# Half of the first U chunks requested from ScalarE's DMA queue instead of SyncE's

**Profiler page.** One profiled execution on the slowest core, in us unless ns is written; L12 is line 12 of the kernel. 1 busy time (PEld: TensorE's weight loads), 2 busy tenths in 40 slices (PEclk: granted clock), 3 DMA queues, 4 the chain that ended last, 5 costly groups with the idle time before them and its releaser, 6 DMA issues.

```text
span 903.8 us, 17705 instructions
## 1 busy us (share of the span) xinstructions
PE 864.4 (96%) x6626; PEld 818.3 (91%) x6626; DVE 542.6 (60%) x1072; ACT 281.2 (31%) x683; POOL 259.1 (29%) x242
## 2 busy tenths in 40 slices
PE   3999998998999999998999999999999999999995
PEld 1888995697989999998999999999999999999994
DVE  4566144774489989994644888886343344333447
ACT  4454335846332111121216888870000000000002
POOL 0020001401352233337441333456223222232220
PEclk8999999999999999999999999999999999999998
DMA  9986553043486799999999999999999999999992
GB/s 369 403 327 239 190 228 142 1 187 133 147 305 163 260 412 410 409 410 379 409 409 410 383 326 332 323 328 381 409 410 408 410 409 408 409 409 409 409 409 109
DMA packets 74558, 294.28 MB, mean 326 GB/s; under 512 B 9218, under 2 KB 9346, under 8 KB 67972
## 3 DMA queue, kind: packets, MB, share of 16 engines
q1 hardware_dynamic: 37444, 161.24, 46.3%
q0 software_dynamic: 28416, 100.78, 29.7%
q10 hardware_dynamic: 8640, 31.46, 8.7%
HBM read 290.73 MB, written 1.05 MB: 323 GB/s over the span
## 4 chain that ended last, share of the span: by engine, by line
PE 50%; DMA 33%; DVE 8%; ACT 3%; issue 3%; POOL 2%; SPq 1%; DVEq 0%; ACTq 0%
PE bank L975 27%; DMA A<-in_peer_v,row_expert 26%; PE bank L984 4%; DMA stage<-in_peer_u_t 4%; PE bank L676 4%; PE bank L677 4%; PE bank L678 4%; DVE sum L1545 3%; DMA A<-in_ada_w 2%; DMA A<-in_w_q 1%; PE bank L696 1%; DVE ring_low L1444 1%; PE bank L772 1%; PE bank L713 1%; POOL A L1827 1%
## 5 line engine op out<-in xcount | busy, mean ns | idle before, releaser
L975 PE MATMUL bank<-A,stage 128*128 128x160 f32 x2048 | 291.6, 301 | 5.6 <-issue 3.4
L975 PEld LDWEIGHTS bank<-A,stage 128*128 128x128 f32 x2048 | 281.6, 191 | 9.9 <-issue 9.7
L1031 PE MATMUL bank<-A,stage 128*128 128x160 f32 x2048 | 278.4, 299 | 0.0
L1031 PEld LDWEIGHTS bank<-A,stage 128*128 128x128 f32 x2048 | 278.2, 190 | 0.0
L1545 DVE SCALAR_TENSOR_TENSOR sum<-A,row_gate,sum 128x1024 f32<-128x1024 f32 x81 | 104.0, 1285 | 131.8 <-DMA A<-in_peer_v,row_expert 128.8
L1843 POOL DMA_INDIRECT A<-in_peer_v,row_expert x84 | 82.8, 986 | 166.1 <-DVE sum L1545 149.1
L1843 POOL DMA_INDIRECT A<-in_peer_u,row_expert x80 | 84.0, 1050 | 131.6 <-DVE row_dot L1532 121.9
L1532 DVE CUSTOM_DVE_ANT_0 A<-A 128x1024 f32<-128x1024 f32 x80 | 97.6, 1221 | 35.9 <-DMA A<-in_peer_u,row_expert 31.8
L1319 ACT ACTIVATE A<-bank 128x480 f32<-128x480 f32 x1 | 0.6, 572 | 276.3 <-PE bank L1031 276.3
L1251 ACT ACTIVATE A<-bank 128x160 f32 (+1 forms) x88 | 26.5, 303 | 160.7 <-PE bank L975 130.5
L678 PE MATMUL bank<-h_hi,ring_low 128*128 128x256 f32 x240 | 68.4, 285 | 0.0
(11 more groups left out here) (259 smaller groups left out, 1215.8 us busy)
## 6 DMA issues: line engine op xcount, KB each, us to landing
stage<-in_peer_u_t SPq DMA_DIRECT2D x128, 512.0 KB
stage<-in_peer_v SPq DMA_DIRECT2D x68, 512.0 KB
stage<-in_peer_v ACTq DMA_DIRECT2D x60, 512.0 KB
A<-in_ada_w SPq DMA_DIRECT2D x14, 1024.0 KB, 7.2
A<-in_w_in SPq DMA_DIRECT2D x11, 1024.0 KB, 7.0
stage<-in_ada_w SPq DMA_DIRECT2D x10, 1024.0 KB, 7.8
A<-in_w_q SPq DMA_DIRECT2D x8, 1024.0 KB, 5.5
A<-in_w_out SPq DMA_DIRECT2D x4, 1024.0 KB, 5.7
```

The costliest lines, as they stand in the source:

```text
L975: mm = pe.matmul(o, stage[j][:, k * P:(k + 1) * P], H2[:, k, 0:ND], start=(k == 0), stop=(k == KD - 1))
L1031: mm = pe.matmul(bank[b][:, n * ND:(n + 1) * ND], stage[c % SLOTS][:, m * P:(m + 1) * P], A3[:, c, :], start=(c == 0 and n == 0), stop=(c ...
```

**Timings so far.**

- median of 3 runs: 901.78 us (900.37 to 904.67)
- the profiled execution, its own time: 905.62 us
- its span: 903.8 us
- busy: PE / DVE / ACT / POOL: 864.4 / 542.6 / 281.2 / 259.1 us
- U chunks on PE (L975), 2048 matmuls: 291.6 us busy, 5.6 us idle before them
- V chunks on PE (L1031), 2048 matmuls: 278.4 us busy, 0.0 us idle before them
- gates on PE (L984), 320 matmuls: 43.7 us busy
- PE in the chain that ended last: 50% of the span; DMA 33%
- DMA over the span: 294.28 MB, mean 326 GB/s

**Task.**

```python
def peer_ffn(h, w_q, sub_keys, u_tab, v_tab):
    ...
        q = (hb @ w_q).reshape(TOKEN_BLOCK, PEER_HEADS, 2, PEER_DKEY // 2)
        s = jnp.einsum('thpd,hpkd->thpk', q, sub_keys).astype(jnp.float32)
        top_s, top_i = lax.top_k(s, PEER_TOPK)
        ...
        best_s, best_pos = lax.top_k(cand_s, PEER_TOPK)
        expert = jnp.take_along_axis(cand_i, best_pos, axis=-1)
        g = jax.nn.softmax(best_s, axis=-1)
        act = jax.nn.gelu(jnp.einsum('thkd,td->thk', u_tab[expert], hb))
        wgt = g.astype(act.dtype) * act
        return jnp.einsum('thk,thkd->td', wgt, v_tab[expert])
```

**Patch.** While the first 88 U chunks run, SyncE requests only the even chunks, 8 to 94. The odd ones, 9 to 95, are requested by ScalarE on its own DMA queue, each right behind the gelu of the chunk that held the same slot. ScalarE already waits there for TensorE's reading of that chunk. From chunk 96 on SyncE requests all U chunks as before. Sizes, slots, sums and the order on TensorE stay.

```diff
--- before.py
+++ after.py
@@ -632,7 +632,11 @@
                 if (matrix, b) == ("w_q", 0):
                     sp.wait_ge(yr_ready, 1)
                     sp.dma_start(g2_row, rows[:, 2 * KEYS:]).then_inc(g2_row_in, 16)
-            with sp.Fori(1, CHUNKS // SLOTS) as i:
+            with sp.Fori(1, MERGE // SLOTS + 1) as i:
+                for j in range(0, SLOTS, 2):
+                    sp.wait_ge(u_read, i * SLOTS + (j + 1 - SLOTS))
+                    sp.dma_start(stage[j], peer_u_t[i * SLOTS + j]).then_inc(stage_full[j], 16)
+            with sp.Fori(MERGE // SLOTS + 1, CHUNKS // SLOTS) as i:
                 for j in range(SLOTS):
                     sp.wait_ge(u_read, i * SLOTS + (j + 1 - SLOTS))
                     sp.dma_start(stage[j], peer_u_t[i * SLOTS + j]).then_inc(stage_full[j], 16)
@@ -1249,6 +1253,8 @@
             def gelu_chunk(j, c):
                 act.wait_ge(u_read, c + 1)
                 act.activation(A3[:, c, :], bank[j % BANKS][:, 0:ND], ACT.Gelu_apprx_tanh).then_inc(a_made, 1)
+                if j % 2:
+                    act.dma_start(stage[j], peer_u_t[c + SLOTS]).then_inc(stage_full[j], 16)
 
             def gelu_beside(j, n, reused=True):
```

**Outcome.** Slower: a run takes 1.1% more time than it did.

The changed kernel takes 913.9 us (median of 10 runs, 911.84 to 915.01) against 904.78 us of the kernel before on the same chip. The ratio is 1.0114, 95% interval [1.0095, 1.0132]: 9 to 10 us slower. Two of the ten runs of the kernel before, 914.32 and 915.77 us, were in the chip's slower state and don't enter the ratio. The profiled spans are 912.3 and 903.8 us.

The account below looks back on a forecast made before the run. The prediction took the kernel, in the U chunks ahead of the gates, as bound by how DMA bandwidth is shared. TensorE's gain of 11.6 us less 6 us given back made -5.6 us: 896 us, range 889 to 904.

Parts of the forecast that it names:

- TensorE would arrive at the first gates earlier: At the first gates: with U chunks on two queues, TensorE arrives some 11 us sooner and can run two groups ahead.
- it had starved for U chunks: Ahead of the gates: TensorE uses up its lead and loses 86 matmuls, some 11.6 us, for lack of U chunks.
- ScalarE has room for the requests: Ahead of the gates: ScalarE is busy only 4 us in 30, so it has room.
- the gathers fall to 3.2 us a row (from 2.6): Ahead of the gates: expert gathers fall from about 205 to about 166 GB/s, 3.2 us a row for 2.6.
- the size of VectorE's delay: At the gates: VectorE comes 6 to 12 us later with its rows, giving back about half of TensorE's gain, 6 us.
- The slack: Before the first gate: VectorE stands waiting 11.4 us, which can take up later rows.
- The other outcome that the forecast named: Choice and rows end 20 us later, past the slack; TensorE waits at third gate group, about 907 us; slower, chance 0.11.

**Why the prediction was wrong.**

The main cause, shown: a second hardware queue for the U chunks takes DMA share from the gathers at a time when the DMA is full, VectorE gets its rows later, and the group of gates that waits for VectorE comes later than before. TensorE waited 16.7 us there, and the kernel became 1.14% slower. With all U chunks ahead of the gates on ScalarE's one queue the kernel took 904.28 us, as before (ratio 1.0007). With half of the U gathers left out, two queues and one took the same time (893.58 and 895.11 us).

- That TensorE would arrive at the first gates earlier was right: 9.8 us (473.0 for 482.8), where some 11 had been forecast. That it had starved for U chunks was right for about half of the 86 matmuls counted as lost. 23 of them are in 370 to 400 us, where every trace with one queue and all gathers has 191 to 200 matmuls and every trace with two queues 223 or 224; about 20 are in 460 to 490 us, where each pair of chunks waited for its transfer. The other 43 are in 400 to 430 us. There TensorE made 10 matmuls from 419.3 to 425.4 us, in pieces inside a chunk and with no U chunk outstanding from 424 to 428 us, and its granted clock was 0.50 from 424 to 427 us. The same stall, shorter or as long, is in the traces with all chunks from ScalarE's queue (13 matmuls from 420.7 to 426.8 us), with the second queue only from chunk 65 on and with it only up to chunk 63. The changed kernel's trace has none. What causes it, and whether two queues end it, stays open.
- That ScalarE has room for the requests was right: all of them on ScalarE gave the time of before.
- That the gathers fall to 3.2 us a row (from 2.6) was right up to 400 us. From VectorE's 6th row to its 27th, 21 rows, the changed kernel takes 3.25 us a row (331.19 to 399.52 us) and the kernel before 2.57 (331.23 to 385.18). Later it was worse: in 440 to 465 us the gathers moved 3.95 MB, 158 GB/s, 3.3 us for a row of 512 KB, for 5.10 MB before.
- The step that failed is the size of VectorE's delay, put at 6 to 12 us, of which TensorE was to give back 6 us of its 11.6. VectorE ended its 57th row, the last ahead of the gates, 20.8 us later (493.3 for 472.5), and TensorE gave back 18.7 us: it was 9.8 us ahead at the first gates and 8.9 us behind after the third group and its chunk. 14.3 us of VectorE's delay stood already when the choice of experts ended: GpSimd's memset, which waits for that, started at 420.4 us for 406.1. The forecast had the price of a row, 3.2 us for 2.6, and doesn't multiply it by the rows: at 0.6 us each the 21 rows up to 400 us alone make 12.6 us, more than the whole delay that it allowed; measured were 0.68 us each, 14.3 us. VectorE takes them between the steps of its choice, so each late row delays the choice, and the gathers behind the memset cannot be asked for sooner. Then the delay grew to 27.6 us at the 45th row (468.27 for 440.65), and shrank to 20.8 at the 57th.
- The slack was read rightly: VectorE had stood 11.4 us waiting for the first gates. But it was not enough for 20.8 us. VectorE's first product with the gates started 9.3 us later (493.23 for 483.98). TensorE may run two groups ahead of VectorE, and that took up only 2.1 us more: the third group, which needs this product in both kernels, started 7.1 us later (496.12 for 488.98).
- The other outcome that the forecast named, with a chance of 0.11 for a slower kernel, is what came: the rows 20 us later, past the slack, and TensorE waiting at the third group. Its time, 907 us, was too low: the kernel before had a median of 904.8 us beside it (the forecast started from 901.8), and after the wait the group and its chunk ran 1.8 us longer.
- One term was missing. In both kernels the gathers pause for some 20 us around the memset (no gather is issued from 390.2 to 409.8 us before, from 404.5 to 424.1 us after). Before, the U queue used the pause to refill its empty slots: alone it moved 3.97 MB from 400 to 410 us, 397 GB/s. After, the slots were full, and from 415 to 425 us the two U queues together moved 2.36 MB, 236 GB/s, TensorE's own pace. From 385 to 450 us, which holds both pauses, the DMA moved 25.9 MB before and 24.4 after: 1.5 MB less, 3.7 us at 409 GB/s. A starved buffer had been filling a hole. What of the 8.5 us this is was not measured by itself.
- Where in time: with the second queue only from chunk 65 on (requests from 400 us) the ratio was 1.0022 [0.9991, 1.0053]; with it only up to chunk 63 it was 1.009 [1.006, 1.0119]. Most of the loss is made while VectorE still chooses the experts. The early and the late delays of VectorE (17.1 and 11.0 us) don't add up to 20.8. In the changed kernel TensorE stands at the third group from 479.4 us on and takes no chunks, and the last rows follow each other every 1.28 us; its rows 45 to 57 take 23.8 us, where with the late part alone they take 37.6. The queues bear it out: from 480 to 496 us the gathers had 5.37 of 6.51 MB, where with the late part alone they had 2.86 of 6.97 MB from 465 to 482 us. No run tests it by itself.

**What to carry to other kernels.**

On a full DMA a second queue gave its stream a larger share here, and the other stream paid; name the engine that waits for it, and follow its delay through every point where a late transfer holds up later requests. Slack at the meeting point is to be set against the sum of delays up to there, row by row, and not against a rounded part of it. A transfer stream that starves may be filling another's pauses, so ending the starvation can leave the DMA idle where it was full.

**What the runs showed of the hardware.**

While both streams had requests outstanding, the shares followed the number of queues and not the number of requests. With U on one queue, from SyncE or from ScalarE, U and the gathers had 1402 and 1402, 1402 and 1401 packets in 440 to 465 us. In 345 to 390 us of the kernel before, with 8 slots for chunks and 4 for gathers, they had 2532 and 2524. Where the U queue had nothing outstanding, the gathers had everything: 1.64 MB of 1.64 in 424 to 428 us. With two queues U took 10.88 of 18.42 MB in 345 to 390 us, 242 GB/s: what TensorE uses, since its slots were then full.

The Trainium skill says in "DMA: Bandwidth & Descriptors", Issuing engines are not separate DMA queues, that initiating DMAs from several engines only saves the sequencer's time. The runs here differ: it also moved the gathers from 51% to 40% of the engines' time, and the kernel by 1.14%.

TensorE made no matmul from 479.4 to 496.1 us, and its granted clock fell: it was 0.50, the lower level of 1.2 GHz, from 484 to 498 us, and 1.00 from 500 us on. These are the stretches 471 to 496, 496 to 501 and 501 to 600 us of the changed kernel, with the columns of the first table:

```profile
471.00:496.00 25.00, 6.82 (x52) 6.36 (x50) 17.95 (x31) 10.54 (x36) 14.56 (x12) 0.73 1.03 408
496.00:501.00 5.00, 4.88 (x24) 4.91 (x25) 3.29 (x7) 0.00 (x0) 2.31 (x3) 0.62 1.04 411
501.00:600.00 99.00, 97.96 (x742) 94.94 (x741) 81.99 (x154) 84.69 (x278) 38.94 (x41) 1.00 0.96 323
```

The gate group behind the wait took 2.04 us, that of a run at the full 2.4 GHz 1.13 us; the mean of 0.62 in 496 to 501 us lies between the two levels. The wait of 11.0 us with the second queue in the early part alone was followed by the same 2.04 us.
